# A decoder trunk on 8 cores: feed-forward and norm temporaries of layer 0 in PSUM, and the values of pairs 2 and 3 projected among the last pair's score tiles

## What was changed

The parts are reordered: keys and queries of pair 3 follow those of pair 2, and the values of pairs 2 and 3 come last, with the score tiles of pair 3 among them (`values_with_pair`). The values times shares of pair 2 move there too; pair 3 gets its own places for its transposed shares and its own PSUM bank for its output. The store of these values and the four splits of the output follow at the end, the residual is loaded earlier, and two more weight places lie over dead keys and over the rotary table. In layer 0's norm and feed-forward, the squares, the normed chunks, the SiLU and the product go to PSUM banks, the last two in one buffer each; the state's taps are summed during the output projection, and for layer 0 enter as the addend of the last column's first tap, in place of a one-column add.

```diff
+LATE_VALUES = [0, 1, 2, 3, 4] + [i + r for r in range(4) for i in (5, 9, 13)]
...
-PARTS = (("v", 0), ("kq", 0), ("kq", 1), ("kq", 2), ("v", 1), ("kq", 3))
+PARTS = (("v", 0), ("kq", 0), ("kq", 1), ("kq", 2), ("kq", 3), ("v", 1))
...
     def values_times_shares(p, n):
         return [("pv", p, TILES[n // 2 - 2])] if n >= 4 and n % 2 == 0 else []
+    def values_with_pair(blk, p):
+        for n, t in enumerate(LATE_VALUES):
+            order.append(("ev", "v", blk, t))
+            for g, units in enumerate(((2,), (14,), (16,))):
+                if n in units:
+                    used(v_unit(blk, g))
+                    used(v_unit(blk, g) + 1)
+            if n == 6:
+                order.append(("sev", blk))
+            if n < 8:
+                order.append(("sx",) + tile(p, n))
+            if n >= 8 and (n - 8) % 3 < 2:
+                order.append(("pv", p - 1 + (n - 8) % 3, TILES[(n - 8) // 3]))
+            order.extend(turn(p, n - 2))
+            order.extend(scale(p, n - 1))
+            order.extend(score(p, n))
+            if n + 2 < NVAL:
+                product_step(("v", blk), n + 2)
+            order.extend(score_cached(p, n))
+            if n == 3:
+                order.append(("cvl", p))
+            elif n == 13:
+                order.append(("hl",))
+        order.append(("vst", blk))
+        order.extend(("pv", x, TILES[3]) for x in (p - 1, p))
+        order.extend(("os", x) for x in range(PAIRS))
     def pair_with_next(p, following):
         for n in range(NPIECE):
             piece_begins(p + 1, n)
             if n < 8:
                 order.append(("sx",) + tile(p, n))
-            order.extend(values_times_shares(p, n))
+            if following != ("v", 1):
+                order.extend(values_times_shares(p, n))
             order.extend(turn(p, n - 2))
             order.extend(scale(p, n - 1))
             order.extend(score(p, n))
             piece_goes_on(p + 1, n, following, score_cached(p, n))
             if n == 3:
                 order.append(("ckl", p + 1))
-            if n in (8, 9) and following == ("v", 1):
-                enable(v_unit(1, 1) + n - 8)
+            if n == 8 and following == ("v", 1):
+                enable(v_unit(1, 1))
         order.append(("kc", p + 1))
-        order.append(("cvl", p + 1))
-    def pair_alone(p):
-        for n in range(12):
-            if n < 8:
-                order.append(("sx",) + tile(p, n))
-            order.extend(values_times_shares(p, n))
-            order.extend(turn(p, n - 2))
-            order.extend(scale(p, n - 1))
-            order.extend(score(p, n))
-            order.extend(score_cached(p, n))
-            if n == 7:
-                enable(U_AOUT + 2, U_AOUT + 3)
-            if n in (2, 4, 6):
-                order.append(("os", n // 2 - 1))
+        if following != ("v", 1):
+            order.append(("cvl", p + 1))
...
-    pair_with_next(1, ("v", 1))
+    pair_with_next(1, ("kq", 3))
     pieces_end(2)
-    values(1, ("kq", 3))
-    pair_with_next(2, ("end", 0))
+    pair_with_next(2, ("v", 1))
     pieces_end(3)
-    pair_alone(3)
-    order.append(("os", PAIRS - 1))
+    enable(v_unit(1, 1) + 1)
+    values_with_pair(1, 3)
     return order
...
+        E_BANK, RAW_BANK = 5, 6
+        DOWN_BANKS = (7, 4, 5, 6)
...
+            if u == v_unit(1, 1):
+                act.wait_ge(scored, 10 * 3)
+                act.wait_ge(k_stored[0], 16 * NG * 2)
+            elif u == v_unit(1, 1) + 1:
+                act.wait_ge(roped, NPIECE * PAIRS)
+            elif u == U_FFN0 + 1:
+                act.wait_ge(pv_done, 4 * PAIRS)
+                act.wait_ge(k_stored[1], 16 * NG * 2)
             act.copy(ring_hi[a_slot(u)], raw(u)).then_inc(w_hi_ready, 1)
...
+            if k >= 3 and z.no == 3:
+                v.wait_ge(n_lo, z.first_out + k - 2)
             v.tensor_tensor(z.xf(k), z.of(k), z.r, ALU.mult).then_inc(n_xf, 1)
...
+        def out_bank(p):
+            return SSQ if p == LAST else BO
+        def outs_before(bank, steps):
+            return max([n + 1 for n, s in enumerate(x for x in steps if x[0] == "pv") if out_bank(s[1]) == bank], default=0)
...
-                    if r == 3:
-                        pe.wait_ge(pt_old_out, 2 * (p + 1))
+                    before = ORDER[:ORDER.index(step)]
+                    if out_bank(p) == BO:
+                        wait_turn_out(pe, [s for s in before if s[0] == "tr"][-1])
+                        olds = sum(s[0] == "tz" for s in before)
+                    else:
+                        wait_turn_out(pe, ("tr", p, r, 1))
+                        olds = 2 * (p + 1) if r == 3 else 0
+                    if olds:
+                        pe.wait_ge(pt_old_out, olds)
                     pe.wait_ge(vs_out, p // BLOCK_PAIRS + 1)
+                    if p >= BLOCK_PAIRS:
+                        pe.wait_ge(proj_out, job_no("v", 1, 13 + r) + 1)
+                    n = outs_before(out_bank(p), before)
                     if n:
                         pe.wait_ge(o_out, n)
-                    blocks = [(v_half(vals[:, s, :], p), pt[:, r, b]) for b, s in
+                    elif p == LAST:
+                        pe.wait_ge(ln_done, NPIECE * PAIRS)
...
                 elif kind == "os":
                     act.wait_ge(proj_full, len(PRODUCTS))
-                    act.wait_ge(o_out, 4 * (p + 1))
+                    act.wait_ge(o_out, tile_count(p, TILES[3]) + 1)
                     act.copy(o_hi[:, p, :], o_a[:, p, :]).then_inc(o_hi_ready, 1)
...
-                elif kind == "sev":
+                elif kind == "hl":
+                    sp.wait_ge(pv_done, tile_count(LAST, 1) + 1)
+                    sp.dma_start(h, a["x_own"]).then_inc(h_in, 16)
+                elif kind == "vst":
...
             off = NQ - n
-            xf = columns(n_xf_buf[:, 0:KC * n], n)
+            squares = (0, 1) if no == 4 else (E_BANK, RAW_BANK)
             return Norm(no, n, lambda k: h[:, k, off:NQ],
-                        ((n_sq0[:, 0:n], n_sq1[:, 0:n]), n_sum[:, 0:n], n_rinv[:, 0:n], lambda k: xf[:, k, :]),
+                        ([ps[:, b, 0:n] for b in squares], n_sum[:, 0:n], ps[:, BX, 0:n],
+                         lambda k: ps[:, (E_BANK, RAW_BANK, 3)[k % 3], 0:n]),
                         (BX, 1), outputs, lambda eng, k: eng.wait_ge(h_added, KC * (no - 3) + k + 1), alive)
...
-                self.gate, self.val, self.e, self.raw = [[b[:, 0:self.m] for b in bufs[2 * i:2 * i + 2]] for i in range(4)]
+                self.gate, self.val, self.e = [[b[:, 0:self.m] for b in bufs[2 * i:2 * i + 2]] for i in range(3)]
+                if l == 0:
+                    self.e, self.raw = [ps[:, E_BANK, 0:self.m]] * 2, ps[:, RAW_BANK, 0:self.m]
...
+        def state_taps_dve(v):
+            v.wait_ge(late_in, 16 * 3)
+            for l in range(2):
+                s0, s1_ = st_sum[:, l, :], st_temp[:, 2 * FC * l:2 * FC * (l + 1)]
+                v.tensor_tensor(s0, st[:, l, 0, :], cw[:, l, 0, :], ALU.mult).then_inc(st_step, 1)
+                v.tensor_tensor(s1_, st[:, l, 1, :], cw[:, l, 1, :], ALU.mult).then_inc(st_step, 1)
+                v.wait_ge(st_step, 3 * l + 2)
+                v.tensor_tensor(s0, s0, s1_, ALU.add).then_inc(st_step, 1)
+            v.wait_ge(st_step, 6)
+            v.tensor_tensor(st_sum[:, 0, :], st_sum[:, 0, :], cw[:, 0, 3, :], ALU.add).then_inc(st_step, 1)
         def aout_dve(v):
             v.wait_ge(h_in, 16)
             for n in range(KC):
...
                 sum_behind(v, F0.norm, n - 1)
+                if n == 4:
+                    state_taps_dve(v)
             sum_behind(v, F0.norm, KC - 1)
...
                 if n == 0:
                     pe.wait_ge(f_raw if z.l else f_lo_ready, z.chunks + c + 1)
+                elif n in (2, 3) and c == 0 and z.l == 0:
+                    pe.wait_ge(f_raw if n == 2 else f_lo_ready, FC)
+                out = ps[:, DOWN_BANKS[n % 4], 0:z.m]
...
-                v.tensor_scalar(to, u[:, 2:n], w[2], w[3], ALU.mult, ALU.add).then_inc(conv_step, 1)
+                v.tensor_scalar(to[:, 0:m - 1], u[:, 2:n - 1], w[2], w[3], ALU.mult, ALU.add).then_inc(conv_step, 1)
+                v.tensor_scalar(to[:, m - 1:m], u[:, n - 1:n], w[2], st_sum[:, l, ch:ch + 1], ALU.mult, ALU.add)
...
-            v.tensor_tensor(to[:, m - 1:m], to[:, m - 1:m], st_sum[:, l, ch:ch + 1], ALU.add)
+            if l:
+                v.tensor_tensor(to[:, m - 1:m], to[:, m - 1:m], st_sum[:, l, ch:ch + 1], ALU.add)
...
         def gated_dve(v, z, c):
             v.wait_ge(conv_done, z.ups + 2 * c + 2)
             v.wait_ge(e_ready, z.chunks + c + 1)
-            if c >= 2 and z.l == 0:
-                v.wait_ge(f_hi_ready, z.chunks + c - 1)
-            to = z.f[:, c, :] if z.l else z.raw[c % 2]
+            if c and z.l == 0:
+                v.wait_ge(f_hi_ready, z.chunks + c)
+                v.wait_ge(f_lo_ready, z.chunks + c)
+            to = z.f[:, c, :] if z.l else z.raw
```

(123 more changed lines are left out.)

12 lines of the change are left out of this document (5 added, 7 removed).

## What the kernel has to compute

```python
def a_mixer(hn, pos, caches, w_in, q_g, k_g, w_out):
    qkv = (hn @ w_in).reshape(n, T, 3, N_GROUPS, A_HEADS, HEAD_DIM)
    for g, (window, dil) in enumerate(A_GROUPS):
        q = rope(rms_norm(qkv[:, :, 0, g], q_g[g]), pos)
        k = rope(rms_norm(qkv[:, :, 1, g], k_g[g]), pos)
        v = qkv[:, :, 2, g]
        ...                                   # banded softmax attention: o, lse
    wts = jax.nn.softmax(jnp.stack(lses, axis=0), axis=0)
    o = jnp.einsum('gnthd,gnth->nthd', jnp.stack(outs, axis=0), wts)
    return o.reshape(n, T, A_HEADS * HEAD_DIM) @ w_out, rows

def conv_ffn(hn, conv_state, w_up, conv_w, conv_b, w_down):
    u = hn @ w_up                             # 1024 -> 2 x 2816
    uc = jnp.concatenate([conv_state, u], axis=1)
    c = sum((conv_w[j] * uc[:, j:j + T] for j in range(CONV_W)), conv_b)
    gate, val = jnp.split(c, 2, axis=-1)
    return (jax.nn.silu(gate) * val) @ w_down, uc[:, T:]
```

## Where the time went without the edit

| | before |
|---|---|
| median of 3 runs | 955.03 us (954.66 to 955.62) |
| the profiled execution | 957.29 us |
| span of its slowest core | 955.5 us (cores: 950.2 to 955.5) |
| busy: TensorE / VectorE / ScalarE / GpSimd | 894.4 / 475.7 / 386.5 / 284.9 us |
| chain that ended last: TensorE / VectorE / issue / ScalarE / DMA | 71 / 15 / 7 / 4 / 2 % |
| granted TensorE clock, mean of the core | 0.961 |

### Profiler output for the unedited kernel

How to read it: one execution, slowest core, us unless ns; L and a number is a source line. 1 busy time by engine, 2 the same in 40 slices (tenths; PEclk the granted TensorE clock), 3 DMA queues, 4 the chain that set the end, 5 groups by cost and what they waited for, 6 DMA issues and landing times.

```text
span 955.5 us, 17436 instructions; the slowest of 8 cores (950.2 to 955.5 us)
## 1 busy us (share of the span) xinstructions
PE 894.4 (94%) x6837; PEld 821.0 (86%) x6837; DVE 475.7 (50%) x1195; ACT 386.5 (40%) x899; POOL 284.9 (30%) x158
## 2 busy tenths in 40 slices
PE   2899999999999999998988999898999989999999
PEld 2799988888878998886777998888999967999998
DVE  1650345444552104454336899999621567344520
ACT  3731545455455115554334433434442357233310
POOL 1511432223233104220024576767894000000000
PEclk9999999999999999998557999999999989999999
DMA  6930763213134206210027345555673980588830
GB/s 180 252 86 19 188 125 93 76 49 99 53 102 128 70 1 184 70 57 15 1 77 213 96 148 157 152 159 151 171 225 126 321 290 2 177 261 292 290 118 15
DMA packets 41051, 126.33 MB, mean 132 GB/s; under 512 B 5463, under 2 KB 13297, under 8 KB 39466
## 3 DMA queue, kind: packets, MB, share of 16 engines
q1 hardware_dynamic: 39338, 113.56, 39.1%
q10 hardware_dynamic: 1536, 11.13, 4.5%
q0 software_dynamic: 96, 0.52, 0.3%
HBM read 121.16 MB, written 15.69 MB: 143 GB/s over the span
## 4 chain that ended last, share of the span: by engine, by line
PE 71%; DVE 15%; issue 7%; ACT 4%; DMA 2%; POOL 1%; SPq 0%; DVEq 0%; ACTq 0%; POOLq 0%
PE ps L604 11%; PE ps L606 10%; PE ps L605 10%; PE ps L1506 8%; PE ps L1065 8%; PE ps L1124 4%; PE ps L1530 4%; PE ps L1028 4%; DVE arena L1564 3%; DVE arena L1559 2%; DVE arena L1562 2%; DVE arena L1566 2%; DVE arena L637 2%; PE ps L1775 2%; PE ps L1838 2%
## 5 line engine op out<-in xcount | busy, mean ns | idle before, releaser
L604 PE MATMUL ps<-xh,w_hi 128*128 128x260 f32 (+3 forms) x720 | 213.5, 296 | 9.3 <-issue 7.5
L606 PE MATMUL ps<-xh,w_lo 128*128 128x260 f32 (+3 forms) x720 | 204.5, 284 | 0.0
L605 PE MATMUL ps<-xl,w_hi 128*128 128x260 f32 (+3 forms) x720 | 204.4, 284 | 0.0
L599 POOL TENSOR_TENSOR w_lo<-w_raw,w_hi 128x1024 fp32r<-128x1024 f32 x52 | 129.2, 2493 | 245.6 <-ACT w_hi L595 245.6
L604 PEld LDWEIGHTS ps<-xh,w_hi 128*128 128x128 f32 x720 | 136.8, 190 | 15.4 <-issue 12.5
L605 PEld LDWEIGHTS ps<-xl,w_hi 128*128 128x128 f32 x720 | 137.1, 190 | 0.8
L606 PEld LDWEIGHTS ps<-xh,w_lo 128*128 128x128 f32 x720 | 136.6, 190 | 0.0
L599 POOL TENSOR_TENSOR w_more<-arena,w_more 128x1024 fp32r<-128x1024 f32 x26 | 64.3, 2485 | 28.5 <-ACT w_more L595 28.5
L1310 POOL TENSOR_TENSOR arena<-arena,rope 128x260 f32<-128x260 f32 (+2 forms) x48 | 39.1, 815 | 100.4 <-ACT arena L1163 100.0
L604 PE MATMUL ps<-xh,w_more 128*128 128x260 f32 (+1 forms) x224 | 64.4, 287 | 4.8 <-issue 4.8
L1227 DVE TENSOR_TENSOR arena<-ps,rope 128x260 f32<-128x260 f32 (+2 forms) x48 | 19.9, 414 | 95.9 <-PE ps L1028 95.8
(11 more groups left out here) (216 smaller groups left out, 1994.0 us busy)
## 6 DMA issues: line engine op xcount, KB each, us to landing
w_raw<-in_weights SPq DMA_DIRECT2D x73, 512.0 KB, 4.6
late_f<-in_weights SPq DMA_DIRECT2D x64, 512.0 KB, 5.6
arena<-in_weights SPq DMA_DIRECT2D x51, 512.0 KB, 4.6
out_cache<-in_cache ACTq DMA_DIRECT2D x23, 356.0 KB, 4.3
arena<-in_x SPq DMA_DIRECT2D x4, 512.0 KB, 9.1
out_v_a<-arena SPq DMA_DIRECT2D x2, 1024.0 KB
out_cache<-in_cache ACTq DMA_DIRECT2D x7, 292.0 KB, 4.2
arena<-in_cache SPq DMA_DIRECT2D x24, 64.0 KB, 3.2
```

What stands on the lines that cost most here:

```text
L599: eng.tensor_tensor(ring_lo[a_slot(u)], raw(u), ring_hi[a_slot(u)].bitcast(F32), ALU.subtract).then_inc(w_lo_dve if lo_on_dve(u) else w_lo ...
L604: pe.matmul(out, w[0], x[0], start=first, stop=False)
L605: pe.matmul(out, w[0], x[1], start=False, stop=False)
L606: return pe.matmul(out, w[1], x[0], start=False, stop=last)
```

## Timing with the edit

The kernel now needs 4.3% less time.

The changed kernel takes 913.87 us in the median of 4 runs (913.58 to 914.45), the kernel before 954.85 us beside it (954.06 to 955.62): a ratio of 0.9572 with a 95% interval of 0.9555 to 0.9588, or 41.0 us less. The forecast was 897 us with a range of 886 to 914.

A forecast was written before the change was run, and what follows sets the result against it. The prediction took the last pair's lone scoring to be held by half clock and waits, and layer 0's up-projection by VectorE. Lone stage, up-projection and norm summed as 955 - 26 - 26 - 6 = 897 us, range 886 to 914.

The forecast's parts named there:

- The binding engine: Layer 0's up-projection: VectorE sets the pace at 6.84 us a pair of chunks; after the change TensorE binds at 5.65 us.
- single buffers: Layer 0's feed-forward: the now single buffers stay hidden behind the convolutions, adding no time.
- that term: Layer 0's up-projection: 22 pairs of chunks each 1.19 us shorter, -26 us.
- What made the pair long: Layer 0's up-projection: product of gate and value at 2.29 us should fall to about 0.53; the one-column add goes too.
- The lone stage: Mixer A, last pair scored alone: 58 us becomes about 29 among value tiles; -26 us after 3 us for the tail.
- the tail: End of mixer A: two fourth value tiles, four output splits in a row and a later value store cost 3 us.
- the halving: Last pair's scores in mixer A: full clock and filled waits cut 58 us to about 29.
- Norm: Norm sums and scaling before layer 0's feed-forward: about 0.45 us instead of 1.43, with a higher clock, -6 us.
- Layer 1: Among the later stages, which were to keep their lengths: no change.
- The other side: Whole kernel: TensorE starved among tiles (+20 us), slow products unhelped by PSUM, single buffers +7 us; about 958 us, slower 0.02.

## Review

### Why the forecast was right on the whole and 17 us too far

**Main cause.** Two parts of about 21 us each. In the up-projection of layer 0, VectorE's operations on two SBUF operands waited out GpSimd's weight splits: an add of a single column took 2.42 us beside a split and 0.15 us without one. VectorE, busy 129.3 of 130 us, so held TensorE back. With only the temporaries in PSUM and the state's taps changed, and the order of the kernel before, the kernel took 934.5 instead of 955.6 us. With the kernel before left as it was but GpSimd's splits cut to 64 of 1024 columns, the product took 0.43 us from SBUF too and the kernel 931.75 us. In mixer A, the last pair's tiles stood alone at a granted clock of 0.59 in the mean of the stage; among the value tiles it is 0.98 (core 4), and the kernel with both parts is 20.6 us shorter than with the first alone. How those 20.6 us divide between the clock and waits that value tiles fill was only estimated.

The Trainium skill, "SBUF — State Buffer", section "Who interferes with whom", calls the ports that VectorE and GpSimd share an exclusive lock, and says that a VectorE instruction with two SBUF inputs contends with a GpSimd instruction that reads SBUF. The runs agree: 2.42 us against GpSimd's own 2.42 us a split when both began together. The wait was not always for one split: in the run with the adds back, one add took 4.65 us, to the end of the second of two splits in a row.

**The binding engine.** The forecast said VectorE set the pace of the up-projection, 6.84 us a pair of chunks, and that TensorE would take over. Right: TensorE is busy 50.00 of 50.00 us at 500 to 550 us in the changed kernel. That single buffers cost nothing there was right too: VectorE is busy 85.1 of 120 us, 4.1 us of a pair's 5.80, where 4.6 were forecast.

**The size of that term.** The forecast for the up-projection was 22 pairs of chunks times 1.19 us, -26 us. Measured on core 4 it is -15.8 us in the up-projection and -2.3 us behind it, 18.1 in all. Two steps were mis-sized. TensorE's pair was put at 5.65 us from a count of 85 matmuls in a window of 10 us, which counts those that only reach into it; the chain's step is 2.90 us a unit, 5.80 a pair, so 22 times 1.04 or 22.9 us. And TensorE had worked ahead of VectorE into free PSUM banks: before, it turned to the down-projection at 667.5 us, 8.7 us before VectorE's last convolution ended at 676.2; after, at 626.4, 1.9 us before 628.3. So 6.8 us of the 22.9 us had never been on TensorE's way through the up-projection: an engine that can run ahead does not lose the full difference of the pace.

**What made the pair long.** The forecast gave the product as the chief cost, 2.29 us, and the add as a lesser one. The runs show that neither alone mattered. With the product and the SiLU of the changed kernel put back in SBUF the product took 1.55 us and the kernel 914.6 us; with its one-column adds put back it took 914.94. VectorE was then busy 114 and 112 of 120 us, against 85 in the changed kernel, and stayed within TensorE's pace. Before, with all of these operations, it was busy 129.3 of 130 us. So these waits cost time only where their sum uses up what VectorE has to spare beside TensorE.

**The lone stage.** The forecast was that the 58 us in which the last pair was scored alone would become 29, less 3 us for the tail, -26 us; measured -21.4 us on core 4. The direction was right, the halving was not. From the first score of the last pair to the last value product the changed kernel takes 100.8 us (376.03 to 476.81). Taking off the 50.9 us that the values took alone before (306.12 to 357.02) and the 8.8 us of pair 2's value products that moved here (three of 1.98 and one of 2.85 us), an estimated 41.1 us are left for the last pair's tiles, not 29. Two premises of the halving fail in the kernel before. The clock was not at half all through the stage: its mean is 0.59 over the 58.5 us on core 4, and 0.58 on core 3, which the forecast read. And the chain of that stage is not all TensorE's: of 56.9 us on core 4, from 441.29 to 498.18, 16 us lie on ScalarE, VectorE and issue.

The runs with idle matmuls among the lone tiles of the kernel before say the same. With six ahead of each score step the mean clock of the stage on core 2 rose from 0.61 to 0.94, and the stage still took 53.8 instead of 58.3 us (951.88 us in all); with three it took 50.4 us at 0.86. Estimates from these two put the stage without any, near full clock, at 43 to 47 us, so that the clock gives 11 to 15 of the 17.4 us that the tiles got shorter. The rest would be waits that value tiles fill, but no run separates the two. The other 4 of the 21.4 us lie ahead of the last pair's tiles, which begin 63.7 us earlier while 59.7 us of work moved behind their start. That part was not tried by itself.

The Trainium skill, "TensorE: Matmul & The Clock Gate", Part 1, gives the clock two levels, 1.2 and 2.4 GHz. The trace agrees: 22 of the same instructions take 5.70 us where 44 take 5.95.

**Norm.** For the output projection and the norm the forecast was -6 us; measured were -4.0 us. The sums fell from 1.43 to 0.42 us each, but the state's taps now stand between them: on core 4 the first, a product of 44 columns from two SBUF operands, took 2.29 us and the next residual add came at 489.81 us, 3.95 us after the one before it, where those ahead of it follow 1.4 us apart. The three that were left then followed 0.67 us apart, so that the last began at 491.15 us instead of some 490.1: an estimated 1 us on the chain. On core 5 the chain ran there over the later store of the values (7.12 us) and the load of the state (4.15 us).

**Layer 1.** Forecast without change; 0.9 us longer on core 4. Its cause is open.

**The other side.** The forecast's way to a slower kernel was that the weight splits and the late store of the values would starve TensorE, that the slow products were slow for a reason that PSUM does not touch, and that single buffers would add time. None of it shows: the product fell to 0.43 us, VectorE has time to spare, and all waits of TensorE that the trace lists for 376 to 477 us on core 4 come to 4.3 us, none of them for a weight split. All terms missed the same way, so nothing cancelled, and 913.87 us lies only 0.13 us inside the end of the range.

### What to carry to other kernels

When VectorE binds a stage in which GpSimd also reads SBUF, look at the mean of each operation with two SBUF operands against its shortest instance: a one-column add at 0.78 us in the mean is waiting, not working. Moving some of the operands to PSUM was enough here; only what exceeded TensorE's pace counted, and what TensorE had run ahead came off the sum. A stage that shows half the clock need not halve when the clock returns: read its mean clock, find how much of it is a chain across engines, and fill it with work that had to be done anyway, since idle matmuls cost their own time (3.4 us of the stage for 48 of them here).

### What the runs showed of the hardware that was not expected

- The wait is lopsided. The 1024-column split and VectorE's short operation hold each other up for what is left of the other: in the kernel before (core 4) a product that began 0.40 us into a split took 2.29 us, ending 0.28 us after it, and the next split took 2.61 instead of 2.41 us.
- How long the wait is goes by what is left of GpSimd's work and not by the size of the waiting operation: 258 columns took 2.29 us there, one column 1.41 us from the middle of the next split to its end, and one column 4.65 us when a second split followed at once.
- Three idle matmuls ahead of each score step kept the clock at 1.00 for 30 us and let it fall to 0.66 in the windows from 470 to 490 us on core 2; with six it was 1.00 until 480 us on cores 2 and 4, and 0.78 and 0.91 in the 10 us after.
- The state's taps, moved off the norm's front into the output projection, held up the residual adds there: behind GpSimd on core 4, behind two DMAs on core 5.
